# Seven Strassen products for half of the inner tiles of the first MLP's way down, read straight from PSUM

## Chip, cores and metric

The program runs on all 8 cores of one Trainium2 chip, the same code on each with its own part of the data. The time is the device time of the slowest core in microseconds (us). An execution's time holds a little more than its span, which runs from the first to the last instruction of a core.

## What is computed

The kernel computes two layers of a trunk of width 1024 over 1024 tokens in float32. Each core owns 128 tokens and computes a window of 640 (its own and the 512 before them), since the second layer attends that far back. The part that is changed is the MLP of the first layer and the residual sum behind it:

```python
def squared_relu_mlp(h, w1, w2):
    return jnp.square(jax.nn.relu(h @ w1)) @ w2

def reference(x, ...):
    for layer in range(DEPTH):
        h = rms_norm(x, mix_norm[layer])
        ...
        x = x + squared_relu_mlp(rms_norm(x, ffn_norm[layer]), w_ffn_in[layer], w_ffn_out[layer])
    return rms_norm(x, final_norm)
```

`w_ffn_in` is 1024 by 4096 and `w_ffn_out` is 4096 by 1024. The RMS norm's factor of a token is a scalar `r`. As relu and square pass it on as `r*r`, it can be applied behind the whole MLP.

## The kernel before, in words

Activations lie transposed: channels on the 128 partitions, the 640 tokens of the window along the free dimension. `X` holds the residual as 8 tiles of 640 columns. Every float32 matrix product is three passes of rounded operands: weights and data are each split into a high and a low part, and the passes are high by high, high by low, low by high. ScalarE (ACT) writes the high part of a weight tile (`W_hi`), VectorE (DVE) then subtracts to get the low one (`W_lo`). `HW` is 320, half of the window. "Split" below means these two writes.

The first MLP runs as four blocks (`FB = 4`, blocks 0 to 3) of 1024 hidden channels. Each block has a way up and a way down.

- **Way up** (`product`, matmuls in L683): a block is 4 pairs of hidden tiles. Each pair is computed by the seven products of Strassen's form, M1 to M7, each of 12 matmuls of 320 columns. The order of the 28 products is the list `ORDER`. A product's weights are one half slot of 512 columns; there are six half slots. ACT copies or DVE adds what each product leaves in PSUM into the tiles `c1` and `c2` (ACT L1143 to L1151, DVE L1664, L1669, L1674), ACT then takes relu and square and casts (`tile_hi`, L1126 to L1132), and DVE writes the low part `A_lo` (`tile_lo`, L1652). In the step of product i both engines split the weights of product i + 5 (`split_product`, ACT L979, DVE L1584 and L1587), and before some of them DVE adds quarters of the raw weights (`put_sum`, L1575).
- **Way down** (`col_unit`, matmuls in L513): 8 units, one for each tile of `X`. A unit is a row of weights, 8 inner tiles by 3 passes by 2 halves of the window, 48 matmuls of 320 columns into two PSUM banks. DVE multiplies the two banks by the norm factor `R` into an SBUF tile `scaled` (L1694) and adds this to `X` (L1697). ACT (L995) and DVE (L1345) split one whole unit of 1024 columns in each unit, two units ahead (`ahead`).

Each engine runs its own instructions in order, and all waits are semaphores that are written out by hand. In the last block ACT and DVE also make the high and low parts of the next layer's input from each finished tile of `X` (L1174, L1348) and add its squares (L1361). The waits of TensorE (PE) that matter below are on the way up: M6 of a pair waits until ACT has copied M1's result (`q_kept`), M7 until ACT has copied M6's (`u_kept`), and M4 until DVE has added M7's (`c22_made`).

## Time and profile before

| | before |
|---|---|
| median of 3 runs | 963.79 us (963.61 to 964.43) |
| time of the profiled execution | 963.9 us |
| its span (slowest core) | 962.1 us |
| spans of the 8 cores | 961.0 to 962.1 us |
| granted TensorE clock, mean of a core | 0.998 to 0.999 |
| first MLP | from 270.2 to 693.6 us of the span |

### The profile page before, as it was taken

The numbers are of one execution on the slowest core, as the hardware profiler recorded it, in microseconds if no ns is written. First come the engines' busy times: TensorE is split into PE (matmuls) and PEld (weight loads), VectorE is DVE, ScalarE is ACT, GpSimd is POOL, SyncE is SP. The second block draws the span as 40 slices with busy tenths as digits, with TensorE's granted clock in tenths as the row PEclk, the third lists the DMA queues.
The fourth block names the chain that finished last, engine by engine and source line by source line (L and its number), as shares of the span: only waits on it lengthen the run. The fifth ranks groups of instructions, "written<-read, shape, count | busy, mean of one in ns | idle before, by whom it ended". The sixth has DMA issues, their size and how long they took to land.

```text
span 962.1 us, 14920 instructions; the slowest of 8 cores (961.0 to 962.1 us)
## 1 busy us (share of the span) xinstructions
PE 952.8 (99%) x6096; PEld 904.9 (94%) x6096; DVE 625.5 (65%) x899; ACT 470.1 (49%) x771; POOL 15.8 (2%) x33
## 2 busy tenths in 40 slices
PE   9999999999999999999999999999999999999997
PEld 7799999999999999999999999999988899978885
DVE  5775676766787536764467446766653276689886
ACT  5612333344467512671158313762333455589985
POOL 0000000010000000000000000000000010000000
PEclk9999999999999999999999999999999999999999
DMA  8521111142122421232123321232164255199994
GB/s 258 180 66 44 46 65 54 57 142 101 66 67 67 132 77 34 88 110 89 45 66 109 111 66 44 89 110 84 49 190 149 65 155 188 51 313 307 343 316 178
DMA packets 32516, 114.74 MB, mean 119 GB/s; under 512 B 3920, under 2 KB 5072, under 8 KB 32320
## 3 DMA queue, kind: packets, MB, share of 16 engines
q1 hardware_dynamic: 29808, 103.30, 33.6%
q0 software_dynamic: 2496, 10.47, 3.6%
q8 instruction: 48, 0.79, 0.3%
q14 instruction: 20, 0.16, 0.1%
q10 hardware_dynamic: 144, 0.02, 0.0%
HBM read 113.25 MB, written 0.52 MB: 118 GB/s over the span
## 4 chain that ended last, share of the span: by engine, by line
PE 95%; DMA 1%; SPq 1%; ACT 1%; DVE 1%; issue 0%; ACTq 0%
PE PS L513 42%; PE PS L683 20%; PE PS L526 19%; PE PS L801 5%; PE PS L518 2%; DMA M<-x_in 1%; PE PS L871 1%; PE PS L858 1%; PE PS L568 1%; PE PS L843 1%; SPq L460 0%; PE PS L595 0%; PE PS L592 0%; PE PS L581 0%; PE PS L551 0%; PE PS L845 0%
## 5 line engine op out<-in xcount | busy, mean ns | idle before, releaser
L995 ACT CAST W_hi<-raw 128x1024 fp32r<-128x1024 f32 x83 | 86.7, 1046 | 137.4 <-PE PS L513 109.6
L513 PE MATMUL PS<-A_hi,W_hi 128*128 128x320 f32 x640 | 146.0, 309 | 0.0
L513 PE MATMUL PS<-A_lo,W_hi 128*128 128x320 f32 x640 | 145.8, 309 | 0.0
L513 PE MATMUL PS<-A_hi,W_lo 128*128 128x320 f32 x640 | 145.7, 309 | 0.0
L1345 DVE TENSOR_TENSOR W_lo<-raw,W_hi 128x1024 fp32r<-128x1024 f32 x83 | 101.3, 1220 | 28.9 <-ACT W_hi L995 27.7
L513 PEld LDWEIGHTS PS<-A_lo,W_hi 128*128 128x128 f32 x640 | 107.1, 188 | 0.0
L513 PEld LDWEIGHTS PS<-A_hi,W_lo 128*128 128x128 f32 x640 | 107.0, 188 | 0.0
L513 PEld LDWEIGHTS PS<-A_hi,W_hi 128*128 128x128 f32 x640 | 106.9, 188 | 0.0
L1694 DVE TENSOR_TENSOR M<-PS,R 128x640 f32<-128x640 f32 x32 | 26.4, 825 | 97.2 <-PE PS L513 97.2
L683 PE MATMUL PS<-G_lo,W_hi 128*128 128x320 f32 x256 | 79.0, 309 | 0.0
L683 PE MATMUL PS<-G_hi,W_lo 128*128 128x320 f32 x256 | 78.9, 308 | 0.0
L683 PE MATMUL PS<-G_hi,W_hi 128*128 128x320 f32 x256 | 78.9, 308 | 0.0
L979 ACT ACTIVATE W_hi<-raw 128x512 fp32r<-128x512 f32 x96 | 58.5, 630 | 41.6 <-PE PS L513 29.9
L513 PE MATMUL PS<-G_hi,W_hi 128*128 128x320 f32 (+1 forms) x272 | 63.8, 316 | 0.0
L513 PE MATMUL PS<-G_hi,W_lo 128*128 128x320 f32 (+1 forms) x272 | 62.2, 310 | 0.0
L513 PE MATMUL PS<-G_lo,W_hi 128*128 128x320 f32 (+1 forms) x272 | 62.1, 310 | 0.0
L683 PE MATMUL PS<-T_hi,W_hi 128*128 128x320 f32 x192 | 59.5, 310 | 0.0
L683 PE MATMUL PS<-T_lo,W_hi 128*128 128x320 f32 x192 | 59.4, 309 | 0.0
L683 PE MATMUL PS<-T_hi,W_lo 128*128 128x320 f32 x192 | 59.3, 309 | 0.0
L526 PE MATMUL PS<-W_hi,G_hi 128*128 128x512 f32 x136 | 53.9, 397 | 0.2 <-DVE G_lo L1348 0.2
L526 PE MATMUL PS<-W_hi,G_lo 128*128 128x512 f32 x136 | 53.8, 395 | 0.0
L526 PE MATMUL PS<-W_lo,G_hi 128*128 128x512 f32 x136 | 53.2, 392 | 0.0
(297 smaller groups left out, 2010.8 us busy)
## 6 DMA issues: line engine op xcount, KB each, us to landing
raw<-weights SPq DMA_DIRECT2D x129, 512.0 KB, 3.6
X<-weights SPq DMA_DIRECT2D x24, 512.0 KB, 12.4
in_g<-weights SPq DMA_DIRECT2D x16, 512.0 KB, 12.1
spare<-weights SPq DMA_DIRECT2D x9, 512.0 KB, 12.0
M<-weights SPq DMA_DIRECT2D x9, 512.0 KB, 12.3
M<-bias_in POOLq DMA_DIRECT2D x13, 320.0 KB, 9.4
X<-x_in SPq DMA_DIRECT2D x8, 320.0 KB, 9.3
X<-x_in POOLq DMA_DIRECT2D x8, 320.0 KB, 9.3
```

The source lines that it names most:

```text
L513: last = pe.matmul(PS[:, pair_of(c) + half, 0:width], w[:, P * k:P * (k + 1)], x[:, k, first + width * half:first + width * (half + 1)], s ...
L518: last = pe.matmul(PS[:, 4 + c % 2, 0:PRE], w[:, P * k:P * (k + 1)], x[:, k, :], start=(n == 0 and i == 0), stop=(n == KT - 1 and i == 2))
L526: last = pe.matmul(to, x, w_part(u, w)[:, cols], start=start and i == 0, stop=stop and i == 2)
L568: last = pe.matmul(PSf[:, at:at + P], k_tok[:, P * b:P * (b + 1)], V0[b][:, P * h:P * (h + 1)], start=(b == 0 or b >= PB), stop=(b >= PB - 1))
L683: last = pe.matmul(up_ps(j, bank), product_w(x, w)[:, P * m:P * (m + 1)], b, start=start and m == 0 and i == 0, stop=(m == PAIRS_FB - 1 an ...
L801: last = pe.matmul(PS[:, half, 0:HW], w[:, P * k:P * (k + 1)], x[:, k, HALO + HW * half:HALO + HW * (half + 1)], start=(k == 0 and i == 0) ...
L843: pe.matmul(to, Q_s[a][:, g, :], K_s[g % 2][a][:, cols], start=True, stop=False)
L858: last = pe.transpose(PT_PS[:, P * b:P * (b + 1)], prob[n % 4][:, P * b:P * (b + 1)], ident)
L979: act.activation(blocks4(product_w(x, 0)), product_raw(fb, j, name), ACT.Copy, scale=-1.0 if name in MINUS else 1.0).then_inc(up_hi, 1)
L995: act.copy(w_part(u, 0), landed_at(u)).then_inc(w_hi, 1)
L1345: dve.tensor_tensor(w_part(u, 1), landed_at(u), w_part(u, 0).bitcast(F32), ALU.subtract).then_inc(w_lo, 1)
L1694: dve.tensor_tensor(halves(scaled[k % 2]), window_of(c + k), halves(R[:, 0:WIN]), ALU.mult).then_inc(unit_read, 1)
```

## The change

On the way down, inner tiles 0 to 3 of a block are taken in pairs by seven products (M1 to M7), and inner tiles 4 to 7 as before (steps S11, S12, S22, S21, named by output half and tile). Two output tiles are made together in 11 steps. The orders of the steps, of the weight items and of what is split ahead are new tables:

```diff
+MIXED = 2
+DOWN = ("M1", "M5", "M2", "M6", "M3", "M7", "S11", "M4", "S12", "S22", "S21")
+DOWN_ITEMS = (("M1", "M5"), ("M2", "M6"), ("M3", "M7"), ("S1",), ("M4",), ("S2",))
...
+DOWN_AHEAD = {1: 0, 3: 1, 5: 2, 7: 3, 8: 4, 10: 5}
```

A product of the way down is 2 inner tiles by 3 passes, 6 matmuls; an S step is 4 by 3, 12 matmuls. A pair of output tiles has 7 by 6 and 4 by 12, 90 matmuls, where it had 96. On PE:

```diff
+                    down(fb, i, "M1", 0, True, [hidden_left(2 * m) for m in first_pairs], mixed_tile(0))
...
+                    down(fb, i, "M5", 2, True, [hidden_right(2 * m) for m in first_pairs])
...
+                    down(fb, i, "M2", 1, True, [hidden_left(2 * m + 1) for m in first_pairs], mixed_tile(1))
+                    pe.wait_ge(down_read, READS * pair + 1)
+                    down(fb, i, "M6", 0, False, [hidden_sum(0, m) for m in first_pairs], sums(0))
+                    pe.wait_ge(down_read, READS * pair + 2)
+                    down(fb, i, "M3", 2, False, [hidden_right(2 * m + 1) for m in first_pairs])
+                    pe.wait_ge(down_read, READS * pair + 3)
+                    down(fb, i, "M7", 0, False, [hidden_sum(1, m) for m in first_pairs], sums(1))
+                    down(fb, i, "S11", 1, False, [hidden_left(k) for k in plain], plain_tile)
+                    pe.wait_ge(down_read, READS * pair + 4)
+                    down(fb, i, "M4", 0, False, [hidden_sum(2, m) for m in first_pairs], sums(2))
```

One PSUM bank gathers M1, M6, M7, M4 and S21 one upon the other; after each of them DVE adds the bank as it then stands to a quarter of `X` or subtracts it, and the next product of that bank waits for this (`down_read` counts these reads, eight for each pair). DVE's work in a pair:

```diff
+                    for n in range(len(DOWN)):
+                        if i == 0 and n == 0:
+                            split_item(down_item(fb, 0, 5))
+                        if n == 0:
+                            down_add(fb, i, 0, a, 0, 0, ALU.subtract, "M1")
+                        if n == 1:
+                            down_add(fb, i, 1, b, 1, 2, ALU.subtract, "M5")
+                        if n == 3:
+                            down_add(fb, i, 2, a, 1, 0, ALU.subtract, "M6")
+                        if n == 5:
+                            down_add(fb, i, 3, b, 1, 0, ALU.add, "M7")
...
+                        if n in DOWN_AHEAD:
+                            x = down_item(fb, i + 1, DOWN_AHEAD[n])
+                            if x < ITEMS * FB:
+                                split_item(x)
...
+                        if fb == FB - 1:
+                            if n == 1 and i:
+                                next_low(2 * i - 2)
+                            if n == 3 and i:
+                                next_low(2 * i - 1)
+                            if n == 8:
+                                next_tile(a)
+                            if n == 10:
+                                next_tile(b)
```

`X` is divided by the norm factor's square once, in block 0, by two rows that ACT writes (`scale_rows`), and multiplied by it once, in the last block (`next_tile`):

```diff
+                    if fb == 0:
+                        dve.wait_ge(scale_kept, 2)
+                        for k in (a, b):
+                            for half in (0, 1):
+                                last = dve.tensor_tensor(quarter(k, half), quarter(k, half), scale_rows[half], ALU.mult)
+                        link(last)
```

The products need differences and sums of the hidden tiles, which are made on the way up: for each of the first two pairs DVE makes one difference and three sums of 320 columns, ACT the high and DVE the low part of each (`diff_hi`, `sum_hi`, `diff_lo`, `sum_tiles`, `sum_lo`). The sums overwrite `c1` and `c2`, so ACT's copy of a later M1 waits for them:

```diff
                     if name == "M1":
                         if j >= 2:
                             act.wait_ge(a_ready, KT * fb + 2 * j - 3)
+                            act.wait_ge(h_sum_ready, 3 * MIXED * fb + 3 * (j - 2) + 2)
                         act.copy(c1[j % 2][:, 0:HW], up_ps(j, 0)).then_inc(q_kept, 1)
...
+                    if name == "M4" and j < MIXED:
+                        diff_hi(fb, j)
...
+                    if name == "M7" and 1 <= j <= MIXED:
+                        sum_hi(fb, j - 1, 0)
+                        sum_hi(fb, j - 1, 1)
```

```diff
                     if name == "M2":
...
+                        if j >= 2 and j - 2 < MIXED:
+                            sum_lo(fb, j - 2, 2)
                         if j:
                             tile_lo(fb, 2 * j - 2)
                     if name == "M3":
...
                         if j:
                             tile_lo(fb, 2 * j - 1)
+                        if 1 <= j <= MIXED:
+                            sum_tiles(fb, j - 1, 0)
+                            sum_tiles(fb, j - 1, 1)
...
+                    if name == "M7" and 1 <= j <= MIXED:
+                        sum_lo(fb, j - 1, 0)
+                        sum_lo(fb, j - 1, 1)
+                        dve.wait_ge(t_made, 3 * PAIRS_FB + 3 * (MIXED * fb + j - 1) + 1)
+                        sum_tiles(fb, j - 1, 2)
```

The raw weights of the first two steps of a way down are added in the same way as those of the way up, with 256 columns instead of 512. In block 0 PE also spreads the norm's root once more (5 transposes behind M1 of the fourth pair). The four tables that POOL's queue loads at the start now share one semaphore.

Three places in the order of the instructions show what is moved.

ACT, way up of block 1, from its copy of M1 of the third pair (L1143, after the change L1316) to its copy of M5 (L1147, L1320). Before:

```order
L1143 COPY M<-PS 128x320 [waits a_ready,up_done]
L979 ACTIVATE W_hi<-raw 128x512 [waits up_sum,up_done]
L1126 ACTIVATE M<-M 128x640 [waits c12_made,q_read]
L1131 ACTIVATE M<-M 128x640 [waits act_step]
L1132 CAST A_hi<-M 128x640 [waits act_step]
L1147 COPY M<-PS 128x320 [waits a_ready,up_done]
```

With the change:

```order
L1316 COPY M<-PS 128x320 [waits h_sum_ready,a_ready,up_done]
L1109 ACTIVATE W_hi<-raw 128x512 [waits up_sum,up_done]
L1271 ACTIVATE M<-M 128x640 [waits c12_made,q_read]
L1276 ACTIVATE M<-M 128x640 [waits act_step]
L1284 CAST A_hi<-M 128x320 [waits h_even]
L1296 CAST TH_hi<-M 128x320 [waits t_made]
L1320 COPY M<-PS 128x320 [waits a_ready,up_done]
```

The copy of M1 now waits for `h_sum_ready` too, which DVE raises when the low parts of the first sums are written, and one more cast (`TH_hi`, the third sum's) stands ahead of the copy of M5.

DVE at the same place, from its sum of M7 of the second pair (L1674, now L1936) to the first sum of raw weights for the fourth pair (L1575, now L1779). Before:

```order
L1674 TENSOR_TENSOR M<-M,PS 128x320 [waits r_kept,up_done]
L1584 SCALAR_TENSOR_TENSOR W_lo<-raw,W_hi 128x512 [waits up_hi]
L1587 TENSOR_TENSOR W_lo<-raw,W_hi 128x512 [waits up_hi]
L1584 SCALAR_TENSOR_TENSOR W_lo<-raw,W_hi 128x512 [waits up_hi]
L1664 TENSOR_TENSOR M<-M,PS 128x320 [waits q_kept,up_done]
L1652 TENSOR_TENSOR A_lo<-M,A_hi 128x640 [waits a_hi]
L1575 TENSOR_TENSOR spare<-raw 128x512 [waits raw_landed3,raw_landed2]
```

With the change:

```order
L1936 TENSOR_TENSOR M<-M,PS 128x320 [waits r_kept,up_done]
L1789 SCALAR_TENSOR_TENSOR W_lo<-raw,W_hi 128x512 [waits up_hi]
L1887 TENSOR_TENSOR TH_lo<-spare,TH_hi 128x320 [waits t_hi]
L1887 TENSOR_TENSOR TH_lo<-M,TH_hi 128x320 [waits t_hi]
L1883 TENSOR_TENSOR M<-M,spare 128x320 [waits a_ready,t_made]
L1792 TENSOR_TENSOR W_lo<-raw,W_hi 128x512 [waits up_hi]
L1789 SCALAR_TENSOR_TENSOR W_lo<-raw,W_hi 128x512 [waits up_hi]
L1921 TENSOR_TENSOR M<-M,PS 128x320 [waits q_kept,up_done]
L1887 TENSOR_TENSOR TH_lo<-M,TH_hi 128x320 [waits t_hi]
L1862 TENSOR_TENSOR spare<-M 128x320 [waits t_hi,h_even]
L1864 TENSOR_TENSOR A_lo<-M,A_hi 128x320 [waits a_hi]
L1779 TENSOR_TENSOR spare<-raw 128x512 [waits raw_landed3,raw_landed2]
```

Five instructions of 320 columns are new in this stretch (three `TH_lo`, the third sum, the difference that goes into `spare`), and the `A_lo` of 640 columns is one of 320; its other half follows later.

DVE, from the last low parts of block 1's way up into the first pair (before: the first units) of its way down. Before:

```order
L1652 TENSOR_TENSOR A_lo<-M,A_hi 128x640 [waits a_hi] x2
L1345 TENSOR_TENSOR W_lo<-raw,W_hi 128x1024 [waits w_hi]
L1694 TENSOR_TENSOR M<-PS,R 128x640 [waits unit_done]
L1697 TENSOR_TENSOR X<-X,M 128x640 [waits unit_read]
L1345 TENSOR_TENSOR W_lo<-raw,W_hi 128x1024 [waits w_hi]
L1694 TENSOR_TENSOR M<-PS,R 128x640 [waits unit_done]
L1697 TENSOR_TENSOR X<-X,M 128x640 [waits unit_read]
```

With the change:

```order
L1867 TENSOR_TENSOR A_lo<-M,A_hi 128x640 [waits a_hi] x2
L1792 TENSOR_TENSOR W_lo<-raw,W_hi 128x512 [waits up_hi]
L1899 TENSOR_TENSOR X<-X,PS 128x320 [waits up_done] x2
L1779 TENSOR_TENSOR spare<-raw 128x256 [waits raw_landed3,raw_landed2]
L1789 SCALAR_TENSOR_TENSOR W_lo<-raw,W_hi 128x256 [waits up_hi]
L1792 TENSOR_TENSOR W_lo<-spare,W_hi 128x256
L1779 TENSOR_TENSOR raw<-raw 128x2x128
L1779 TENSOR_TENSOR raw<-spare,raw 128x2x128 [waits up_sum]
L1899 TENSOR_TENSOR X<-X,PS 128x320 [waits down_read,up_done]
L1792 TENSOR_TENSOR W_lo<-raw,W_hi 128x256 [waits up_hi]
L1792 TENSOR_TENSOR W_lo<-raw,W_hi 128x256
L1779 TENSOR_TENSOR raw<-raw 128x2x128 [waits up_sum]
```

The two sums `X<-X,PS` for M1 and M5 stand behind both `A_lo` and a split of 512 columns, and five instructions on weights stand between them and the sum for M6.

## Rows read from the trace of the kernel before

**Rows 1.** The page, busy time of each engine (us, share of the span, instructions).

```profile
PE 952.8 (99%) x6096; PEld 904.9 (94%) x6096; DVE 625.5 (65%) x899; ACT 470.1 (49%) x771; POOL 15.8 (2%) x33
```

**Rows 2.** The chain that ended last, in order of time: start us, us, what.

```profile
320.67 56.32 PE PS L513 x384
376.98 49.23 PE PS L683 x336
426.21 56.32 PE PS L513 x384
```

**Rows 3.** Windows of block 1, up and down: us; PE, PEld, DVE, ACT, POOL busy; PEclk, DMA share, GB/s.

```profile
376.98:426.21 49.23, 49.23 (x339) 49.23 (x338) 35.60 (x58) 33.99 (x61) 0.00 (x0) 1.00 0.31 97
426.21:482.53 56.32, 56.32 (x387) 56.32 (x386) 25.66 (x31) 11.99 (x16) 0.00 (x0) 1.00 0.22 67
```

**Rows 4.** Timeline of DVE, start of block 1's way down: start us, us, what, idle before.

```profile
427.38 0.83 DVE L1652 TENSOR_TENSOR A_lo<-M,A_hi 128x640 fp32r<-128x640 f32 x1 [0.53 <-ACT A_hi L1132]
429.81 0.83 DVE L1652 TENSOR_TENSOR A_lo<-M,A_hi 128x640 fp32r<-128x640 f32 x1 [1.60 <-ACT A_hi L1132]
...
433.29 0.82 DVE L1694 TENSOR_TENSOR M<-PS,R 128x640 f32<-128x640 f32 x1 [1.31 <-PE PS L513]
434.15 0.83 DVE L1697 TENSOR_TENSOR X<-X,M 128x640 f32<-128x640 f32 x1
```

**Rows 5.** Timeline of DVE, second to fourth pair of block 1's way up.

```profile
400.66 0.83 DVE L1652 TENSOR_TENSOR A_lo<-M,A_hi 128x640 fp32r<-128x640 f32 x1 [0.78 <-ACT A_hi L1132]
401.41 0.69 DVE L1584 SCALAR_TENSOR_TENSOR W_lo<-raw,W_hi 128x512 fp32r<-128x512 f32 x1
402.01 0.48 DVE L1674 TENSOR_TENSOR M<-M,PS 128x320 f32<-128x320 f32 x1
402.41 0.69 DVE L1584 SCALAR_TENSOR_TENSOR W_lo<-raw,W_hi 128x512 fp32r<-128x512 f32 x1
...
405.63 0.69 DVE L1584 SCALAR_TENSOR_TENSOR W_lo<-raw,W_hi 128x512 fp32r<-128x512 f32 x1 [1.94 <-ACT W_hi L979]
...
406.64 0.82 DVE L1652 TENSOR_TENSOR A_lo<-M,A_hi 128x640 fp32r<-128x640 f32 x1
407.38 0.69 DVE L1575 TENSOR_TENSOR spare<-raw 128x512 f32<-128x512 f32 x1
...
408.58 0.69 DVE L1575 TENSOR_TENSOR raw<-raw 128x512 f32<-128x512 f32 x1
409.30 0.69 DVE L1575 TENSOR_TENSOR raw<-spare,raw 128x512 f32<-128x512 f32 x1
```

**Rows 6.** Timeline of ACT in the same stretch.

```profile
400.54 0.63 ACT L979 ACTIVATE W_hi<-raw 128x512 fp32r<-128x512 f32 x1
401.63 0.43 ACT L1143 COPY M<-PS 128x320 f32<-128x320 f32 x1 [0.46 <-PE PS L683]
401.95 0.64 ACT L979 ACTIVATE W_hi<-raw 128x512 fp32r<-128x512 f32 x1
402.48 0.73 ACT L1126 ACTIVATE M<-M 128x640 f32<-128x640 f32 x1
403.24 0.74 ACT L1131 ACTIVATE M<-M 128x640 f32<-128x640 f32 x1
404.01 0.73 ACT L1132 CAST A_hi<-M 128x640 fp32r<-128x640 f32 x1
...
408.15 0.63 ACT L979 ACTIVATE W_hi<-spare 128x512 fp32r<-128x512 f32 x1 [0.81 <-DVE spare L1575]
408.69 0.41 ACT L1151 COPY M<-PS 128x320 f32<-128x320 f32 x1
```

**Rows 7.** Groups of DVE by form: count, busy us, mean ns.

```profile
L1348 DVE SCALAR_TENSOR_TENSOR G_lo<-X,gains,G_hi 128x640 fp32r<-128x640 f32 x20 | 17.6, 881 | 7.8 <-ACT G_hi L1174 7.8
...
L1832 DVE TENSOR_TENSOR M<-M 128x256 f32<-128x256 f32 x2 | 0.8, 416 | 0.0
```

**Rows 8.** Groups of ACT by form.

```profile
L1115 ACT CAST T_hi<-M 128x320 fp32r<-128x320 f32 x12 | 5.1, 454 | 0.1
```

More of the change, by code:

```diff
@@ L136, in link, with in_mlp0, places @@
         self.eng.wait_ge(self.sem, self.k)
-def is_up(u):
-    return U_MLP0 <= u < U_K1 and (u - U_MLP0) // KT % 2 == 0
+def in_mlp0(u):
+    return U_MLP0 <= u < U_K1
 def whole(n):
-    return sum(not is_up(u) for u in range(n))
-def places(first, more, skip_up=False):
-    free, made, taken, products = [(i, None, N_UNITS) for i in range(first)], first, [], []
+    return sum(not in_mlp0(u) for u in range(n))
+def places(first, more, skip=False):
+    free, made, taken, items = [(i, None, N_UNITS) for i in range(first)], first, [], []
     for u in range(N_UNITS):
-        if skip_up and is_up(u):
-            if (u - U_MLP0) % KT == 0:
-                for x in range(0, PRODUCTS, 2):
-                    place, before, times = free.pop(0)
-                    products += [(2 * place + half, before) for half in (0, 1)]
-                    free.append((place, ("product", len(products) - 1), times - 1))
+        if skip and in_mlp0(u):
+            if u == U_MLP0:
+                slots = [(-1, 2 * place + half, before) for place, before, _ in free for half in (0, 1)]
+                for x in range(ITEMS * FB):
+                    _, slot, before = slots.pop(0)
+                    items.append((slot, before))
+                    slots = sorted(slots + [(last_step(x), slot, ("step", last_step(x)))], key=lambda of: of[0])
+                ends = sorted((max(step for step, slot, _ in slots if slot // 2 == place), place) for place in range(first))
+                free = [(place, ("step", step), N_UNITS) for step, place in ends]
             taken.append((None, None))
@@ L695, in summed, with hidden_left, hidden_right, hidden_sum @@
                 return T_hi[:, i, m, :], T_lo[:, i, m, :]
+            def hidden_left(k):
+                return A_hi[:, k, 0:HW], A_lo[:, k, 0:HW]
+            def hidden_right(k):
+                return A_hi[:, k, HW:WIN], A_lo[:, k, HW:WIN]
+            def hidden_sum(n, m):
+                return TH_hi[:, n, m, :], TH_lo[:, n, m, :]
+            def down(fb, i, name, bank, start, tiles, ready=None):
+                n = DOWN_STEP_ITEM[name]
+                pe.wait_ge(up_ready, down_item(fb, i, n) + 1)
+                for m, of in enumerate(tiles):
+                    if ready is not None and i == 0:
+                        pe.wait_ge(*ready(m))
+                    hi, lo = of
+                    for p, (w, b) in enumerate(((0, hi), (0, lo), (1, hi))):
+                        last = pe.matmul(down_ps(i, bank), down_w(fb, i, name, w)[:, P * m:P * (m + 1)], b,
+                                         start=start and m == 0 and p == 0, stop=(m == len(tiles) - 1 and p == 2),
+                                         skip_group_check=True)
+                last.then_inc(up_done, 1)
@@ L999, in square @@
                     act.wait_ge(ss_added, KT * v + k - 1)
[L1000 removed]
+                act.activation((SQ1, c1)[v - 1][k % 2], X[:, k, :], ACT.Square).then_inc(sq_ready, 1)
             def norm_root(v, blocks):
@@ L1167, in _ @@
                         norm_factor(1, WIN, bank=0, func=ACT.Square)
-                tile_hi(fb, KT - 1)
-                u = U_MLP0 + 2 * KT * fb + KT
-                for k in range(KT):
-                    ahead(u, k)
-                    if fb == FB - 1:
-                        act.wait_ge(x_made, k + 1)
-                        act.activation(G_hi[:, k, HALO:HWIN], X[:, k, :], ACT.Copy, scale=gained(2, k)).then_inc(g_hi, 1)
-                        square(2, k)
+                    if fb == 0 and i == AT[3, "M5"]:
+                        act.wait_ge(spread_done, 3)
+                        for half in (0, 1):
+                            act.activation(scale_rows[half], PSf[:, HW * half:HW * (half + 1)],
+                                           ACT.Square).then_inc(scale_kept, 1)
+                tile_hi(fb, KT - 1)
+                for i in range(PAIRS_FB):
+                    for n in range(len(DOWN)):
[5 more added lines that the diff above has]
+                                split_item(x)
+                            elif n in (8, 10):
+                                split(U_K1 + (n == 10))
+                        if fb == FB - 1 and n == 1 and i:
+                            next_tile(2 * i - 1)
+                        if fb == FB - 1 and n == 10:
+                            next_tile(2 * i)
+            next_tile(KT - 1)
             split(U_K1 + 2)
@@ L1705, in keys_in @@
+            next_low(KT - 2)
+            next_low(KT - 1)
             def keys_in(g):
```

391 lines of the change are left out of this document (273 added, 118 removed).

## The prediction

> **What bounds the kernel now.** I read the page first: PE is busy for 99% of the span, every other engine for 65% or less [rows 1]. The chain of waits in order of time then shows the first MLP as one unbroken run of matmuls, 49.23 us for the 336 of a way up and 56.32 us for the 384 of a way down, with nothing between them [rows 2]. That is 0.1467 us a matmul, 1.76 us for a product of 12 and 0.88 us for one of 6. The windows of block 1 show the clock at full speed and DVE busy for 35.6 of 49.2 us on the way up, but for only 25.7 of 56.3 us on the way down [rows 3]. So a matmul less is time less, but only while DVE and ACT answer PE in time. On the way up they answer it closely: ACT's copy of M6's result (third pair) starts at 408.69 and lasts 0.41 [rows 6], and M7, the 20th product, starts at 376.98 + 19 x 1.758 = 410.4. The slack is 1.3 us.
>
> **What a step costs its engine** is the distance between starts. DVE: 640 columns 0.75 (400.66 to 401.41), 512 columns 0.60, 320 columns 0.40, and 0.12 more where an instruction waits for the one before it (408.58 to 409.30 is 0.72) [rows 5]. For 256 columns the trace has a mean duration of 416 ns [rows 7]; less the same 0.09 overlap it is 0.33. ACT: copy of 320 columns 0.32, split of 512 columns 0.53, relu 0.76, square 0.77 [rows 6]; cast of 320 columns 454 ns [rows 8], less the overlap 0.36. A result of DVE reaches ACT 0.08 us after its end (407.38 + 0.69, then 408.15) [rows 5, 6]. A step of PE that was held I let start 0.05 us after its release, an estimate, since no wait of PE stands in the rows.
>
> **Removed.** 6 matmuls for each pair of output tiles, 24 a block, 96 in all: 24 x 0.1467 = 3.5 us a block, 14.1 us in all. The multiplication by `R` and the sum into `X`, 0.8 us each for every unit [rows 4], also go; they lie beside PE and give nothing.
>
> **Way up, every block.** DVE gets in each of the first two pairs a difference, three sums and three low parts of 320 columns, 7 x 0.40, with a wait and one more start: about 3.0 us. It idles some 3 us in a period of seven products (12.3 us); 1.94 us of it is a wait for ACT [rows 5]. ACT gets four casts a pair, less half a cast. What matters is where the new steps stand. I follow them in block 1's own times:
> - Second pair: DVE's low part starts at 400.66 as now, since its ACT work is not moved. Behind it stand 0.75 + 0.12 + two sums 0.80 + split 0.60 + sum of M7 0.40 + split 0.60 + two low parts 0.80: the sums are ready at 404.8. ACT's copy of M1 of the third pair now waits for them. It ran at 401.63 [rows 6], so ACT starts 3.2 us late.
> - ACT then needs 0.32 + 0.53 + 0.76 + 0.77 + 0.36 + 0.36 + 0.32 + 0.63, to 408.9, before DVE can split M7's weights. DVE needs 0.04 + 0.60 + four steps of 0.40 + 0.69, to 411.8, until M5's raw sum is there. ACT needs 0.08 + 0.54 + 0.36 + 0.41, to 413.25, until M6 is copied. M7 was due at 410.4: **stall of 2.9 us**.
> - The same ping-pong goes on. ACT's low-part inputs are ready at 416.4; DVE's ten steps behind (4.7 us) let ACT copy the fourth pair's M1 at 421.3, and M6, due at 420.3, starts at 421.7: 1.4 us. ACT's next nine steps (5.5 us) copy M6 by 426.8; M7 was due at 425.2: 1.5 us. DVE then stands before 2.4 us of weights of the first down step (five steps of 256 columns, with 0.5 for ACT between), 0.40 + 0.40 + 0.74, and 1.0 for the second step, before it adds M7 at 432.5; M4 was due at 430.3: 2.3 us.
>
> Together 8.1 us a block. This is the term I know least. Its near end is 0 (all of it absorbed), its far end 12 (the fifth and sixth new step each miss by a split more). I take the worked value, since each link stands in a row.
>
> **Way down, first pair of a block.** The low part of hidden tile 7 starts at 429.81 and lasts 0.83 [rows 4], 4.4 us after PE ended the way up [rows 2]. DVE's sum of M1 stands behind it and a split of 512 columns, so it ends at 4.4 + 0.6 + 0.5 = 5.5 at the earliest. PE wants it after three products, 2.6 us: a stall of 2.9 us even with a punctual way up. With the late one tile 7 comes at 5.5 and the stall is 4.0. M7 then waits 1.5 more, since DVE has only now begun with the weights.
>
> **Way down, every later pair.** Take 0 at the pair's M1. M5 ends at 1.76. DVE adds it (to 2.19), adds raw weights (2.52; result 2.60), waits for ACT's two casts (about 0.5, to 3.16), writes two low parts (3.83), adds twice with a wait between (4.61), and only then adds M6's bank, to 5.09. M6 ended at 3.52 and M7 is due at 4.40: it starts at 5.15. **Stall 0.8 us** for pairs 1 and 2, 0.9 for pair 3, which has the next way up's 512 columns there. So of 0.88 us saved in a pair some 0.8 go back. The other reads find DVE free: S steps are 1.76 long.
>
> **Block 0 alone.** Four multiplications of `X` in front of each pair, 4 x 0.40 + 0.12 = 1.7 us. In the first pair they come on top: 4.0 + 1.7 + 1.5 = 7.2. In pairs 1 to 3 DVE ends its sum of M1 at 3.5 instead of 2.64 (stall 0.9) and M6's comes 1.5 late: 2.4 each, 7.2. On the way up the token sums, the norm factor and the two new scale rows sit in the same chain: 1.2 more. PE's five extra transposes hide in these stalls; if those were not there they would cost some 0.6.
>
> **Block 3 alone.** `next_low` (0.79 by [rows 7], with a sum of 640 columns, 0.75) stands between the weights and M6's sum, and again before M7's: in pairs 1 and 2 the stalls are 2.6 + 0.3, in pair 3, which has no weights to prepare, 0.5. The work behind the MLP starts with as much in hand as before.
>
> **Sum** against the profiled execution (963.9 us; span 962.1, median of the three runs 963.8, so nothing to correct): block 0: 9.3 + 7.2 + 7.2 - 3.5 = 20.2. Blocks 1 and 2: 8.1 + 5.5 + 2.5 - 3.5 = 12.6 each. Block 3: 8.1 + 5.5 + 2.9 + 2.9 + 0.5 - 3.5 = 16.4. In all +61.8: **1026 us**.
>
> **Weights and memory.** DMA brings the same bytes; its share is 0.22 to 0.31 here [rows 3] and the four raw places are freed by the same kind of step, 10 us and more before the next use. I cost it at nothing; PE's stalls only widen that cover.
>
> **Rivals.**
> - *The way up absorbs its new work.* For it: DVE's 13.6 us outside its busy time against some 8 us of new work [rows 3]. Against: the chain above. The stalls of the way down stay, with 2.9 for the first M6: 4.4 + 2.5 - 3.5 = 3.4 in blocks 1 and 2, 9.8 in block 0, 7.2 in block 3, which gives +23.8, **988 us**.
> - *The clock falls in the stalls.* The trace shows full speed throughout [rows 3], and PE without a gap before it [rows 2]; after the change it stands for 3 to 6 us at least twice a block. If each of the eight longest stalls is followed by one to four products at half speed, 1.76 us more each, this adds 14 to 56 us: **1040 to 1080 us**. The Trainium skill (TensorE: Matmul & The Clock Gate, Part 1: The HAM clock gate) says that throttled is the default state and activity releases it, so idling gives the clock back to 1.2 GHz; by it the sum would lie at the near end of this, and no row here shows it.
> - *Everything is hidden: faster.* PE never waits in the first MLP, and 96 matmuls less give 963.9 - 14.1 = **950 us**. The place is DVE's sum of M1 in each first pair; it decides at 2.6 us after the way up. It would need the low parts of tiles 6 and 7 two items earlier than rows 4 show. If only that one came late the gain would already be down to 2.5 us.
> - *The change does not do what it says.* The order of the instructions shows 90 matmuls a pair and the waits where the diff puts them; I give this nothing.
>
> **Chances.** The worked chain 0.69, the punctual way up 0.15, the clock 0.12, hidden 0.03, and 0.01 for landing on no change. About 0.2% (2 us) is what a measurement of this kernel can tell from none. Slower is then 0.96, faster 0.03, same 0.01. The forecast is the likeliest case. The range starts just below 988, and reaches the clock's near end on the other side: 985 to 1045.
>
> **What would show it.** In the profile after: PE idle of 50 to 75 us inside the first MLP, released by ACT's copies (M7 and M6 of the third and fourth pair) and DVE's sum of M7 on the way up, and by DVE's `X<-X,PS` on the way down; each way up about 57 instead of 49.2 us; the first M6 of a way down 6 to 7 us behind its M1, and M7 5.15 us behind M1 in later pairs. A granted clock under 1 in these stretches would speak for the second rival. Ways up of 49 us would show my chain wrong, and an MLP shorter than 423 us the whole forecast.

## The result and the profile after

| | before | after |
|---|---|---|
| median (4 runs each) | 963.73 us | 1032.78 us (1032.43 to 1033.06) |
| ratio | | 1.0715, 95% interval 1.0696 to 1.0733 |
| span of the slowest core, profiled | 962.1 us | 1031.1 us |
| granted clock, mean of a core | 0.998 to 0.999 | 0.979 to 0.984 |

The change makes the kernel 7.15% slower. (In the experiments `e2_read_first` and `e3_block_start` two of the cores had a clock of 0.956 to 0.962, which the other six did not show, so these two are judged by the spans and traces of the six.)

The page of after, busy time of each engine, and from its 40 slices the granted clock in tenths. It answers to [rows 1]:

```profile
PE 964.4 (94%) x6005; PEld 906.6 (88%) x6005; DVE 715.8 (69%) x1227; ACT 509.0 (49%) x917; POOL 15.8 (2%) x33
...
PEclk9999999999999899999999899999899999999999
```

91 matmuls went (96, against 5 new transposes), but PE is now idle for 67 us of the span and not 9. DVE has 90 us more work, and three slices of PEclk, all in the MLP, are below 90% of full speed. The list of what PE waited for (total us, times, longest), of which before had nothing in this MLP:

```profile
PE PS L784 <- DVE X L1899: 34.0, 21, 5.4
PE PS L752 <- ACT M L1326: 15.1, 8, 2.6
PE PS L752 <- DVE M L1936: 6.8, 6, 1.9
...
PE PS L752 <- ACT M L1316: 1.0, 2, 0.5
```

L752 is the way up, L784 the way down. L1899 is DVE's sum of a PSUM bank into `X` (`down_add`), L1326 ACT's copy of M6, L1936 DVE's sum of M7, L1316 ACT's copy of M1. In all 56.9 us in 37 waits. The windows of after, the four blocks' ways up and down in turn (columns as in [rows 3], which answer to the third and fourth):

```profile
269.25:328.81 59.56, 53.91 (x353) 52.40 (x353) 47.15 (x91) 40.23 (x83) 0.00 (x0) 0.97 0.21 72
328.81:397.99 69.18, 57.40 (x363) 55.55 (x362) 46.45 (x101) 20.07 (x41) 0.00 (x0) 0.95 0.21 66
397.99:455.00 57.01, 51.58 (x338) 50.79 (x338) 41.40 (x80) 35.71 (x72) 0.00 (x0) 0.97 0.22 69
455.00:516.78 61.78, 55.44 (x362) 53.99 (x362) 39.90 (x85) 20.05 (x41) 0.00 (x0) 0.97 0.23 70
516.78:573.81 57.03, 50.56 (x339) 49.25 (x338) 41.39 (x80) 35.71 (x72) 0.00 (x0) 1.00 0.22 73
573.81:637.45 63.64, 56.79 (x362) 55.34 (x362) 39.90 (x85) 20.05 (x41) 0.00 (x0) 0.95 0.22 69
637.45:694.46 57.01, 51.57 (x338) 50.78 (x338) 41.38 (x80) 35.71 (x72) 0.00 (x0) 0.97 0.22 72
694.46:762.68 68.22, 59.23 (x363) 57.29 (x362) 48.38 (x96) 27.80 (x52) 0.00 (x0) 0.92 0.20 63
```

| block | forecast | measured | way up | way down |
|---|---|---|---|---|
| 0 | +20.2 | +21.9 | +9.1 (forecast 9.3) | +12.9 (10.9) |
| 1 | +12.6 | +13.2 | +7.8 (8.1) | +5.5 (4.5) |
| 2 | +12.6 | +15.1 | +7.8 (8.1) | +7.3 (4.5) |
| 3 | +16.4 | +19.7 | +7.8 (8.1) | +11.9 (8.3) |

The before side is 49.23 and 56.32 us [rows 2, 3], and 106.80 for block 0. The four sum to +70.0; the MLP begins 0.9 us earlier, which gives the span's +69.0. All that is missing from the forecast stands in the ways down, and most of it is a matter of the clock. The eight cores run the same code, so they can be compared. On core 6 block 2's way down had the same waits and no matmul at half speed; on core 5, the one above, 20 matmuls of it ran at half speed, and it took 2.35 us more:

```profile
573.75:635.04 61.29, 54.16 (x362) 52.85 (x361) 40.05 (x85) 20.21 (x41) 0.00 (x0) 1.00 0.22 73
```

61.29 is 5.0 over the way down before, where the forecast had 4.5. PE at the first M6 of block 1's way down (timeline of after: start us, us, what, idle before):

```profile
457.32 0.31 PE L784 MATMUL PS<-A_hi,W_lo 128*128 128x320 f32 x1
461.32 0.41 PE L784 MATMUL PS<-TH_hi,W_hi 128*128 128x320 f32 x1 [3.69 <-DVE X L1899]
461.58 0.31 PE L784 MATMUL PS<-TH_lo,W_hi 128*128 128x320 f32 x1
461.72 0.31 PE L784 MATMUL PS<-TH_hi,W_lo 128*128 128x320 f32 x1
...
462.62 0.47 PE L784 MATMUL PS<-A_lo,W_hi 128*128 128x320 f32 x1
462.89 0.47 PE L784 MATMUL PS<-A_hi,W_lo 128*128 128x320 f32 x1
...
464.50 0.64 PE L784 MATMUL PS<-TH_hi,W_hi 128*128 128x320 f32 x1 [0.34 <-DVE X L1899]
```

Three things are read here. The stall is 3.85 us from start to start (4.00 less the 0.15 of a matmul), where the list of waits has 3.69. The first matmul behind a stall takes 0.25 to the next start and not 0.15. And from 462.4 on starts lie 0.267 apart, 1.2 GHz and not 2.4, after PE had stood. On this core 121 matmuls of the MLP ran at half speed, 0.12 us more each, 14.5 us in all: 36 on the ways up and 85 on the ways down, the latter 10.2 us.

### The profile page after: what moved, and what is told of

It is laid out like the page before. It is cut to its first block, busy times and chain, and to the rows that moved or that the text cites. A ratio compares the mean times of both kernels' runs of the same rounds, so it can differ in the third digit from the quotient of the medians.

```text
span 1031.1 us, 15434 instructions; the slowest of 8 cores (1026.2 to 1031.1 us)
## 1 busy us (share of the span) xinstructions
PE 964.4 (94%) x6005; PEld 906.6 (88%) x6005; DVE 715.8 (69%) x1227; ACT 509.0 (49%) x917; POOL 15.8 (2%) x33
## 4 chain that ended last, share of the span: by engine, by line
PE 72%; DVE 14%; ACT 8%; issue 5%; DMA 0%; ACTq 0%; DVEq 0%; SPq 0%
PE PS L595 20%; PE PS L582 17%; PE PS L784 16%; PE PS L752 6%; PE PS L930 5%; DVE W_lo L1792 3%; DVE raw L1779 2%; ACT W_hi L1109 2%; PE PS L587 2%; DVE X L1899 2%; ACT M L1276 1%; DVE W_lo L1789 1%; DVE spare L1779 1%; DVE A_lo L1867 1%; ACT M L1271 1%
## 5 line engine op out<-in xcount | busy, mean ns | idle before, releaser
L1792 DVE TENSOR_TENSOR W_lo<-raw,W_hi 128x512 fp32r<-128x512 f32 (+1 forms) x160 | 86.2, 555 | 56.8 <-ACT W_hi L1109 29.3
L784 PE MATMUL PS<-A_hi,W_lo 128*128 128x320 f32 x384 | 121.6, 317 | 0.0
L784 PE MATMUL PS<-A_hi,W_hi 128*128 128x320 f32 x384 | 121.6, 317 | 0.0
L784 PE MATMUL PS<-A_lo,W_hi 128*128 128x320 f32 x384 | 121.5, 316 | 0.0
L1899 DVE TENSOR_TENSOR X<-X,PS 128x320 f32<-128x320 f32 x128 | 61.2, 484 | 49.6 <-PE PS L784 48.5
L752 PE MATMUL PS<-T_hi,W_hi 128*128 128x320 f32 x192 | 61.8, 322 | 23.0 <-ACT M L1326 15.1
L1141 ACT CAST W_hi<-raw 128x1024 fp32r<-128x1024 f32 x51 | 53.3, 1047 | 60.6 <-PE PS L582 29.8
L1540 DVE TENSOR_TENSOR W_lo<-raw,W_hi 128x1024 fp32r<-128x1024 f32 x51 | 62.2, 1220 | 27.4 <-ACT W_hi L1141 26.8
L752 PE MATMUL PS<-G_hi,W_hi 128*128 128x320 f32 x256 | 80.3, 314 | 0.0
L752 PE MATMUL PS<-G_lo,W_hi 128*128 128x320 f32 x256 | 80.2, 313 | 0.0
L752 PE MATMUL PS<-G_hi,W_lo 128*128 128x320 f32 x256 | 79.9, 312 | 0.0
L784 PEld LDWEIGHTS PS<-A_lo,W_hi 128*128 128x128 f32 x384 | 74.8, 195 | 0.0
L784 PEld LDWEIGHTS PS<-A_hi,W_lo 128*128 128x128 f32 x384 | 74.7, 194 | 0.0
L784 PEld LDWEIGHTS PS<-A_hi,W_hi 128*128 128x128 f32 x384 | 74.6, 194 | 0.0
L1124 ACT ACTIVATE W_hi<-raw 128x256 fp32r<-128x256 f32 x96 | 38.2, 414 | 58.9 <-PE PS L784 43.9
L784 PE MATMUL PS<-TH_hi,W_hi 128*128 128x320 f32 x96 | 34.5, 360 | 34.0 <-DVE X L1899 34.0
L1789 DVE SCALAR_TENSOR_TENSOR W_lo<-raw,W_hi 128x512 fp32r<-128x512 f32 (+1 forms) x64 | 39.8, 622 | 33.0 <-ACT W_hi L1109 25.3
L752 PEld LDWEIGHTS PS<-T_hi,W_hi 128*128 128x128 f32 x192 | 36.6, 190 | 27.4 <-ACT M L1326 17.4
```

The source lines that it names most:

```text
L752: last = pe.matmul(up_ps(j, bank), item_w(x, w)[:, P * m:P * (m + 1)], b, start=start and m == 0 and i == 0, stop=(m == PAIRS_FB - 1 and i ...
L784: last = pe.matmul(down_ps(i, bank), down_w(fb, i, name, w)[:, P * m:P * (m + 1)], b, start=start and m == 0 and p == 0, stop=(m == len(ti ...
L1124: last = act.activation(blocks4(down_w(fb, i, name, 0)[:, 0:P * MIXED]), down_raw(fb, i, name), ACT.Copy, scale=-1.0 if name in MINUS_DOWN ...
L1141: act.copy(w_part(u, 0), landed_at(u)).then_inc(w_hi, 1)
L1540: dve.tensor_tensor(w_part(u, 1), landed_at(u), w_part(u, 0).bitcast(F32), ALU.subtract).then_inc(w_lo, 1)
L1789: last = dve.scalar_tensor_tensor(out=lo, in0=of(name), scalar=-1.0, in1=hi, op0=ALU.mult, op1=ALU.subtract)
```

## The experiments

Theory A is the prediction's: PE waits where a step of DVE or ACT stands too far back in its engine's order. The rivals are that DVE and ACT have no room (B), and that the clock adds to what a stall costs.

**e1_up_waits.** The wait of ACT's M1 copy for the hidden sums goes to the M6 copy, which is what overwrites them:

```diff
 if name == "M1":
...
-    act.wait_ge(h_sum_ready, 3 * MIXED * fb + 3 * (j - 2) + 2)
...
 if name == "M5":
...
+    act.wait_ge(t_made, 3 * PAIRS_FB + 3 * (MIXED * fb + j - 2) + 2)
...
 if name == "M6":
...
+    act.wait_ge(h_sum_ready, 3 * MIXED * fb + 3 * (j - 2) + 2)
```

> The change with one wait moved on the way up: ACT's copy of M1 no longer waits for the low parts of the hidden sums (it writes the other half of the tile); the copy of M6, which overwrites their source, waits instead, and the copy of M5 for the two sums themselves. Work and its order are the same. Theory A (the handshake between ACT and DVE makes the stalls of the way up): the 2.5 us stall at M7 of the third pair, 1.3 us at M7 of the fourth and the M6 wait go, some 2 us before M4 of the fourth pair stay; each way up takes 50 to 52 instead of 57 us and the total is 1005 to 1012 us. Rival B (DVE simply has too much work on the way up): no change, 1028 to 1034 us, with the stall moved to another place. If the clock rises with it, the gain is up to 3 us larger.

Measured 1013.75 us, ratio 1.0518 (1.0488 to 1.0549). PE's waits on ACT's M6 copy fell from 15.1 us to nearly nothing, DVE's M7 sum (here L1938) keeps 8.2:

```profile
PE PS L784 <- DVE X L1901: 32.8, 19, 5.4
PE PS L752 <- DVE M L1938: 8.2, 8, 1.9
...
PE PS L752 <- ACT M L1328: 1.0, 4, 0.4
```

So the wait that the change put on M1's copy is the cause of the stalls at M7. The time is 2 us above A's range, so A had the gain too large. The ways up of blocks 1 to 3 take 52.2 us each, just above A's 50 to 52, and block 0's 54.7, since M4 of the third and of the fourth pair still wait for DVE's sum of M7, 0.57 and 1.75 us in block 1. On the ways down little changed: block 1's stall of 3.85 us at M6 is now followed by 21 matmuls at half speed, where after has 9.

**e2_read_first.** DVE reads M5 and M6 before it prepares the next pair's first weights:

```diff
-DOWN_AHEAD = {1: 0, 3: 1, 5: 2, 7: 3, 8: 4, 10: 5}
+DOWN_AHEAD = {3: 0, 5: 1, 6: 2, 7: 3, 8: 4, 10: 5}
```

> The change with DOWN_AHEAD = {3: 0, 5: 1, 6: 2, 7: 3, 8: 4, 10: 5}: DVE adds M6's bank to X before it begins with the next pair's first weights. Theory A (M7 waits because those weights stand ahead of the read): the 0.9 to 1.0 us stall before M7 goes in every later pair (1.3 us in block 0, 2.5 to 2.9 us in block 3), a later pair takes 13.2 instead of 14.2 us in blocks 1 and 2, in all 16 to 20 us less: 1012 to 1017 us. Rival (the read or the weights are bound by their own speed, so the wait moves to M4 or to the next M1): under 6 us less, 1027 us or more.

Measured 1023.6 us, ratio 1.062 (1.0589 to 1.0651). On the six cores the spans are 1013.9 to 1016.3 against 1026.2 to 1031.1, 15 us less. With the 1.8 us by which a time exceeds the slowest span that is 1018 us, just above A's 1012 to 1017 and far from the rival's 1027. PE's waits on `down_add` go from 34.0 us in 21 to (core 3, the slowest of the six):

```profile
PE PS L784 <- DVE X L1899: 22.7, 11, 5.4
```

In block 1's later pairs no stall over 0.15 us is left. The 0.9 us of each was the place of the weights, not DVE's load.

**e3_block_start.** The low parts of hidden tiles 6 and 7 and a split go behind the first pair's sums of M1 and M5:

```diff
-tile_lo(fb, KT - 2)
-tile_lo(fb, KT - 1)
 for i in range(PAIRS_FB):
...
-    if i == 0 and n == 0:
-        split_item(down_item(fb, 0, 5))
...
     down_add(fb, i, 1, b, 1, 2, ALU.subtract, "M5")
+    if i == 0:
+        tile_lo(fb, KT - 2)
+        tile_lo(fb, KT - 1)
+        split_item(down_item(fb, 0, 5))
```

> The change with DVE's first two reads of each way down ahead of the low parts of hidden tiles 6 and 7 and of the split of S2. Theory A: M6 of the first pair no longer waits 3.9 us (5.6 in block 0) but about 1 (2.7 in block 0), yet the work that DVE has been relieved of there now stands ahead of the read of M6, so M7 waits 3 to 4 us instead of 0.7 to 1.3: 0.5 to 1.5 us less a block, 1027 to 1031 us in all. Rival (the place of the read alone costs the 3.9 us): 2.5 to 3 us less a block, 1021 us or less.

Measured 1043.76 us, ratio 1.0798 (1.0724 to 1.0873, loose); on the six cores the spans are 1028.3 to 1031.7: nothing gained, where A had 2 to 6 us. The place explains it. In block 1, on core 4, one of the six, M6 now waits 0.97 us, but M7 3.40, as A has them, since the two low parts, the split and the weights of the next pair (458.44 to 462.90) stand between M5's sum and M6's. DVE on that core:

```profile
457.64 0.88 DVE L1899 TENSOR_TENSOR X<-X,PS 128x320 f32<-128x320 f32 x2
458.44 1.58 DVE L1867 TENSOR_TENSOR A_lo<-M,A_hi 128x640 fp32r<-128x640 f32 x2
459.93 0.68 DVE L1792 TENSOR_TENSOR W_lo<-raw,W_hi 128x512 fp32r<-128x512 f32 x1
...
462.90 0.48 DVE L1899 TENSOR_TENSOR X<-X,PS 128x320 f32<-128x320 f32 x1
```

The two waits are 4.4 us together, where after has 4.5. A stall taken from one step passed to the next one that needed the same queue.

**e4_scale.** Block 0's scaling of a later pair goes into the pair before, behind S22:

```diff
-if fb == 0:
-    dve.wait_ge(scale_kept, 2)
...
+if fb == 0 and i == 0:
+    scale_pair(0)
...
     down_add(fb, i, 6, b, 1, 3, ALU.add, "S22")
+    if fb == 0 and i < PAIRS_FB - 1:
+        scale_pair(i + 1)
```

> The change, with block 0's multiplication of X for pairs 1 to 3 done in the pair before, behind its sum of S22 (where VectorE waits for TensorE), and not ahead of the pair's own sum of M1. Pair 0 is left. The stalls of block 0's later pairs are 2.4 us each in the trace after (M6 and M7 together), those of block 1's later pairs 0.9. Theory A (every sum of M6 and M7 is late by the four multiplications that stand ahead of the pair): the three pairs of block 0 fall to 0.9 us, 4.5 us less: 1028 us. Theory B (the multiplications must be paid wherever they stand, since VectorE has no idle time in block 0): within 1 us of 1033. With the half speed that follows the stalls of block 0 gone as well, theory A gives up to 4 us more, 1024.

Measured 1028.88 us, ratio 1.0678 (1.0647 to 1.0709), 3.9 us less. In block 0 the later pairs stall 0.88, 0.89 and 1.04 us, as in block 1. A holds. No further gain from the clock.

**e6_before_stall.** The kernel before, without the change, but PE waits at each way down until all eight hidden tiles are there. This prices a stall by itself:

```diff
-ready=(lambda k, fb=fb: (a_ready, KT * fb + k + 1)) if n == 0 else None)
+ready=(lambda k, fb=fb: (a_ready, KT * fb + KT)) if n == 0 else None)
```

> The kernel before, with one longer wait on PE: at the start of each way down it waits until all 8 hidden tiles are split, not tile by tile. No other stall is there, so this prices one of 4.4 us by itself. If a stall costs only its own time: 4 x 4.4 = 17.6 us more, 981 us, granted clock 0.998 as before. If the clock falls after it as in the profile of the change (12 matmuls at half speed, 1.4 us): 987 us, granted clock about 0.995 or less.

Measured 993.33 us, ratio 1.0301 (1.0271 to 1.0331), over both expectations. The waits (four, 18.2 us), and windows of block 1: the stall, what follows, and the rest:

```profile
PE PS L513 <- DVE A_lo L1652: 18.2, 4, 4.5
```

```profile
433.60:438.30 4.70, 0.20 (x2) 0.00 (x0) 2.48 (x3) 4.50 (x7) 0.00 (x0) 0.88 0.41 136
438.35:444.20 5.85, 5.85 (x22) 5.85 (x23) 1.20 (x1) 0.00 (x0) 0.00 (x0) 0.52 0.29 90
444.20:500.00 55.80, 55.80 (x383) 55.80 (x382) 23.80 (x29) 8.42 (x11) 0.00 (x0) 1.00 0.15 48
```

22 matmuls took 5.85 us at a granted clock of 0.52, where 22 x 0.1467 is 3.23: 2.6 us more. Four times 4.71 (start to start) and 2.6 make 29.3, which is the difference of the spans, 991.4 less 962.1.

**e8_before_short.** The same with seven of the eight tiles.

> The kernel before, with TensorE's first product of each way down held until seven of the eight hidden tiles are ready (not all eight, as in the run with a stall of 4.55 us). Hidden tile 6's low part starts 2.4 us ahead of tile 7's, so each of the four stalls should be 2.1 us. Theory A (a stall costs only its length unless it is long): 4 x 2.1 = 8.4 us, 972 us, clock 0.998. Theory B (each stall of TensorE costs the clock as well, about 3 us each, as behind the stalls of 4.55): 984 us, clock 0.99.

Measured 978.96 us, ratio 1.0155 (1.014 to 1.017), between the two. The four stalls are 2.29 us each from start to start. On the slowest core PE then ran on at full speed for 1.0 to 1.5 us and at half for twelve matmuls, 1.4 us more for each stall. Block 1 (the rows hold two matmuls each, so starts 0.29 apart are full speed and 0.53 half):

```profile
431.74 0.53 PE L513 MATMUL PS<-A_hi,W_hi 128*128 128x320 f32 x2 [2.13 <-DVE A_lo L1652]
432.11 0.45 PE L513 MATMUL PS<-A_lo,W_hi 128*128 128x320 f32 x2
432.39 0.45 PE L513 MATMUL PS<-A_hi,W_lo 128*128 128x320 f32 x2
...
433.45 0.73 PE L513 MATMUL PS<-A_hi,W_lo 128*128 128x320 f32 x2
433.98 0.73 PE L513 MATMUL PS<-A_hi,W_hi 128*128 128x320 f32 x2
```

So a short stall can cost the clock too, though less: on this core 15.1 us for 9.2 of stall, against 29.3 for 18.8. It need not. The other seven cores have the same stalls of 2.29 us, and behind 8 of their 28 no matmul ran at half speed; behind the other 20, eleven or twelve did. Core 0, the ways down of blocks 0 and 1, each behind such a stall:

```profile
322.66:379.05 56.39, 56.39 (x384) 56.39 (x385) 24.20 (x29) 10.01 (x12) 0.00 (x0) 1.00 0.20 66
430.57:488.50 57.93, 57.93 (x384) 57.93 (x385) 24.20 (x29) 10.01 (x12) 0.00 (x0) 0.97 0.19 63
```

A stall of 2.29 us thus cost either 2.4 us or 3.9. With 4.71 us all 32 stalls of the eight cores were followed by half speed.

**e5_all.** The moves of e1, e2, e3 and e4 together, with the third read also ahead of hidden tile 7, and `next_low` behind a pair's last reads:

```diff
-if n == 1 and i:
+if n == 7 and i:
     next_low(2 * i - 2)
-if n == 3 and i:
+if n == 9 and i:
     next_low(2 * i - 1)
```

> The change with all its moves together: ScalarE's M1 copy without the wait for the sums (the wait at M6's), the reads of M5 and M6 ahead of the weights' preparation in every pair, the first three reads of a block ahead of the low parts of hidden tiles 6 and 7 and the split, the scaling of X one pair early, next_low behind the last reads of a pair. Theory A (the stalls are the places of VectorE's and ScalarE's steps, and the clock falls only behind stalls of over 2 us): what is left is some 2.7 us in each way up (M4 of the fourth pair the longest) and 1 to 3 us in each first pair of a way down, 16 to 22 us in all, against 14.1 us of matmuls less, and little half speed: 966 to 978 us. Theory B (VectorE and ScalarE have too little idle time for the new work, so that a stall taken out comes back at the next place): over 995 us.

Measured 979.99 us, ratio 1.0171 (1.0142 to 1.0201), clock 0.996 to 0.997, 2 us above A's range and 15 below B's. It is 53 us faster than after, where the single moves e1, e2 and e4 gave 19, some 15 (by the six cores) and 4. The other 15 come from three things that no run takes apart: the clock (22 matmuls at half speed on the slowest core, not 121), e3's move, which can pay once the weights no longer follow, and the place of `next_low`, which was not moved alone.

**e7, e9, e10, e11, e12.** Each takes the stalls that the trace before it showed, and moves the step that stood ahead. The first edit,

```diff
+if i in (AT[2, "M7"], AT[3, "M7"]):
+    split_item(ITEMS * fb + i - 1 + EARLY)
+if i and i not in (AT[2, "M7"] - 1, AT[3, "M7"] - 1, PRODUCTS - 1):
     split_item(ITEMS * fb + i + EARLY)
```

is e7's (DVE: `c22`'s sum of the third and fourth pair ahead of the split before it, the way up's last split behind M1's sum). e9 puts that split behind M5's sum, scales `X` a quarter at a time and puts the hidden sums' low parts ahead of M7's split. e10 calls, directly behind the last sum into `c12`,

```diff
+def first_sums(fb):
+    down_add(fb, 0, 0, 0, 0, 0, ALU.subtract, "M1")
+    down_add(fb, 0, 1, 1, 1, 2, ALU.subtract, "M5")
```

and lets ACT copy M4 ahead of hidden tile 6. e11 scales two quarters of `X` in block 0 where DVE idled 0.85 us on the way up. e12 puts `c22`'s sum ahead of `c11`'s in the fourth pair, and ACT's copy of M6 ahead of the split before it in the third.

> The previous version with all moves together, and five more: VectorE's sum of M7 of the third and fourth pair of a way up stands ahead of the split of the step before; the last split of a way up stands behind the sum of M1; the first split for the second pair behind the sum of M7; in block 0 nothing of VectorE waits for ScalarE ahead of the scaling of the first pair; in block 3 next_tile of a pair's second tile stands behind the next pair's first two reads, and next_low behind the sums of S11 and S22. Theory A (each stall left is the place of a step of VectorE): of the 5.0 us left in each of blocks 1 to 3 some 1.5 stay, block 0's first pair falls from 2.7 to about 1 and with it the half speed behind it, block 3's two of 1.4 us go: 960 us, 957 to 965. Theory B (VectorE's idle time is used up, so that what is taken out comes back at the next place): within 4 us of 980.

> The previous version with the stalls that its trace still showed taken one by one: the last split of a way up behind the sum of M5 (it waited for ScalarE's cast and held M3 by 1.1 us in each block); the fourth pair's sum of M7 ahead of the low part of a hidden tile (0.5 us in each block); the low parts of the hidden sums ahead of M7's split (0.4 in each block); block 0's scaling one quarter of X at a time, each ahead of its own sum (2.0 and the half speed behind it, 1.3, and 0.6); in block 3 ScalarE's tile behind its casts and the last split behind the next pair's sums (2.5 in all, of which I expect half). Theory A (stalls are places of steps): 4.4 + 2.2 + 1.6 + 2.5 + 1.2 = 12 us less: 961 us, 958 to 966. Theory B (what is taken out comes back elsewhere): 969 to 973.

> The previous version with its two stalls at the start of each way down (0.98 us ahead of M6 and 0.97 ahead of M3, and 0.1 behind each) taken out: VectorE sums M1 and M5 of the first pair directly behind the way up's last sum into c12, since TensorE is then 1.7 us into the way down, and not behind a hidden tile's low part and two splits; the sum of M6 ahead of the last split; ScalarE copies M4's result ahead of hidden tile 6, in a place where it idled 0.77 us. Block 0's scaling for the later pairs is spread over S11 and S22. Theory A: 8.6 us less for the four starts, about 1.5 given back where S11 waits for hidden tile 7, 1.5 less in block 0: 961 us, 958 to 964. Theory B (tile 7's low part now becomes the wait, at full length): 966 to 969.

> The previous version, whose blocks 1, 2 and 3 already take less than before (104.5, 104.3 and 105.2 us against 105.55) while block 0 takes 109.85 against 106.8. Only block 0 is changed: the first two quarters of X are scaled where VectorE waited 0.85 us for ScalarE on the way up, the quarter of M6 of later pairs behind the sum of M5 (VectorE idles there), and the last split of a pair behind the next pair's first two sums. Theory A: of block 0's stalls of 1.28 and 1.51 us (with 0.1 behind each) some 0.4 stay: 2.6 us less, 962.2 us, 961 to 963.5, ratio to the kernel before 0.998. Theory B (VectorE is full in block 0 and the stalls come back elsewhere): within 0.5 us of 964.8.

> The previous version with two more steps moved, both on the way up of every block: VectorE's sum of the fourth pair's M7 ahead of its sum of M2 (M7 ends 1 us before VectorE comes to it; M4 waits 0.37 to 0.48 us and loses 0.1 behind), and ScalarE's copy of the third pair's M6 ahead of the split of the step before, where it waited for VectorE (M7 waits 0.36 us and loses 0.1). Theory A: 0.45 to 0.55 us for each of eight stalls, 3.7 us less: 959.4 us, ratio to the kernel before 0.9955. Theory B (the steps that are put behind become late in their turn): 962 to 963.5, no difference from before that can be measured.

| | median us | ratio, 95% interval | A expected | B expected |
|---|---|---|---|---|
| e7_more | 972.63 | 1.0091 (1.0074 to 1.0107) | 957 to 965 | 976 to 984 |
| e9_best | 969.44 | 1.0059 (1.0046 to 1.0072) | 958 to 966 | 969 to 973 |
| e10_last | 964.77 | 1.0011 (1.0002 to 1.0021) | 958 to 964 | 966 to 969 |
| e11_block0 | 963.12 | 0.9994 (0.9984 to 1.0003) | 961 to 963.5 | 964.3 to 965.3 |
| e12_two | 962.53 | 0.9986 (0.9977 to 0.9996) | 959.4 | 962 to 963.5 |

Four of the five came out above A's figure, and e9 and e12 landed where B had them. Each time the stall aimed at shrank or went, and a part of it came back at another step: e7's last split waited for ACT's cast and held M3 by 1.1 us; e9 got 3.2 of 12 us, since the sum of M1 still stood behind a split (0.98 us ahead of M6 in each block); e12 removed M7's 0.36 us and found 0.42 at M4 of the same pair. That is B, on a small scale. The windows of e12, block 1's way up and way down:

```profile
378.48:428.48 50.00, 49.74 (x338) 49.23 (x337) 39.31 (x76) 34.14 (x68) 0.00 (x0) 1.00 0.26 81
428.48:482.83 54.35, 54.11 (x363) 52.86 (x362) 40.23 (x89) 20.88 (x44) 0.00 (x0) 1.00 0.26 83
```

The program has as many instructions of PE, DVE and ACT as after (6005, 1227 and 917), DVE's busy time on this way down is within half a microsecond of it (39.90 there), and PE idles hardly at all. So the 69 us were order, not load. But 104.35 us for the block against 105.55 is 1.2 gained of the 3.5 that 24 matmuls are worth. The rest lies in about ten small holds of a block, 0.1 to 0.4 us each with the 0.1 behind it. The whole MLP takes 422.2 us against 423.5. The best version is 1.3 us faster than the kernel before. Its interval (0.9977 to 0.9996) excludes 1, but the difference of 0.14% is below the 0.2% that the prediction named as what can be told.

## Why the prediction was right, and where it was not

The forecast was 1026 us in 985 to 1045, slower; it came to 1032.78. Step by step:

- **Removed matmuls, 14.1 us.** As forecast: the page has 6005 matmuls for 6096, and where PE is not held their starts lie 0.147 apart, as before.
- **Way up, 8.1 us a block.** Measured 7.8, by the chain that was worked out. M7 of the third pair was forecast to wait 2.9 us and waits 2.48 (431.08 to 433.71), M7 of the fourth 1.5 and 1.34, M4 2.3 and 2.10. M6 of the fourth pair (1.4) waited 0.68 in block 2, where M4 of the third pair, for which the forecast had no wait, had waited 0.58 ahead of it. In block 1 neither waited, since PE came to them late from twelve matmuls at half speed. e1 shows that the wait on M1's copy is what started the chain. ACT in block 1's third pair:

```profile
428.70 1.15 ACT L1109 ACTIVATE W_hi<-raw 128x512 fp32r<-128x512 f32 x2
429.76 0.42 ACT L1324 ACTIVATE M<-PS 128x320 f32<-128x320 f32 x1
432.36 0.63 ACT L1109 ACTIVATE W_hi<-spare 128x512 fp32r<-128x512 f32 x1 [2.17 <-DVE spare L1779]
...
433.24 0.42 ACT L1326 COPY M<-PS 128x320 f32<-128x320 f32 x1
```

  ACT itself idles 2.17 us for DVE ahead of the copy for which PE waits. Neither engine is full; they wait for each other in turn.
- **First pair of a way down, 4.0 and 1.5 us.** Measured 3.85 and 1.29 on core 6 in block 2, where no half speed comes between. Where it does, M7 waits less, since PE comes to it late: 0.66 in block 1 of core 5, and next to nothing in its blocks 0 and 3. DVE's queue is the one forecast: two low parts and a split, then the sums at 460.79:

```profile
457.91 0.82 DVE L1867 TENSOR_TENSOR A_lo<-M,A_hi 128x640 fp32r<-128x640 f32 x1
459.44 0.82 DVE L1867 TENSOR_TENSOR A_lo<-M,A_hi 128x640 fp32r<-128x640 f32 x1 [0.72 <-ACT A_hi L1287]
460.19 0.68 DVE L1792 TENSOR_TENSOR W_lo<-raw,W_hi 128x512 fp32r<-128x512 f32 x1
460.79 0.88 DVE L1899 TENSOR_TENSOR X<-X,PS 128x320 f32<-128x320 f32 x2
```

- **Later pairs, 0.8, 0.8, 0.9.** Measured 0.88, 0.88, 1.04; e2 removed them by order alone.
- **Block 0's scaling, 2.4 in each later pair.** Measured 2.4 to 2.5 (M6 and M7 together); e4 took it to block 1's values. **Block 3's `next_low`**: 2.49, 2.85, 0.45 for 2.9, 2.9, 0.5.
- **The clock: the step that failed.** The sum held it at nothing and priced it as a rival that adds 14 to 56 us. It came beside the forecast, not in its place. Of the 36 matmuls at half speed on the ways up the 24 of blocks 1 and 3 changed nothing: block 1's way up at a granted clock of 0.97 took 57.01 us, block 2's at 1.00 took 57.03. There DVE and ACT set the pace. On the ways down the 21 matmuls of block 0, 9 of block 1, 20 of block 2 and 35 of block 3 are 10.2 us. e6 and e8 show such a price without the change. The Trainium skill's rule (TensorE: Matmul & The Clock Gate, Part 1: The HAM clock gate), that idling returns the engine to 1.2 GHz, agrees with the starts 0.267 us apart behind these waits, though not behind each of them.
- **What the sum left out besides.** The 0.1 us that the first matmul behind a wait loses was in no term; it is 2.1 us for the 21 waits of the ways down. Against it, M7 of the first pair waited some 2 us in the four blocks and not 6. 10.2 and 2.1 less 4 are 8.3 of the 9.4 us by which the ways down exceed the forecast; the ways up are 1.1 below it. So the total came as near as it did in part because terms that were too large made up for some of what was left out.
- **The rival of the punctual way up (988 us)** fell: it would need the wait on M1's copy to be met in time, and e1 without that wait still took 1013.75. **Everything hidden (950)** would need what no further order of the same work reached: 962.53 with all steps in better places.
